# A chunk-band attention and convolution layer on eight cores: new instruction orders, a slot of its own for the sample tile, and paced weight loads

## The edit

The five written orders (TensorE, ScalarE, VectorE, GpSimd, SyncE) are replaced. In the new ones tiles 7 to 12 and 18 to 24 follow one pattern that moves by one tile per period; the first tiles, those around the sample tile and the last ones have irregular orders of their own. The sample tile gets a seventh slot in the rings of keys and values, so that no other tile waits for it. A weight chunk's load also waits for the landing of the third chunk ahead of it (PACE = 3). The scratch of the dynamic DMAs is halved. The number and shapes of the units stay.

```diff
+PACE = 3
...
+def slot(n):
+
+    return RING if n == SAMPLE else ordinal(n) % RING
...
 def earlier_reader(n):
 
-    if n == SAMPLE + 1:
-        return SAMPLE
-    if ordinal(n) < RING:
-        return None
-    return n - 3 if n == SAMPLE + 2 else n - 2
+    p = ordinal(n) - 2
+    return None if n == SAMPLE or p < RING - 2 else p if p < SAMPLE else p + 1
 
...
 PE_ORDER = order("""
-    g_7.1 p_7.1 Pb_10 wo_8 S_9.3 Pa_10 wo_8.1 V_9.1 Pv_10 S_10 Pz_10 Pq_11 Ph_11 S_10.1 V_9.2 V_9.3 Pc_11 g_8 Pk_11 S_10.2 V_10 p_8 st_10 g_8.1 p_8.1 Pb_11 Pa_11 S_10.3 wo_9 wo_9.1 S_11 V_10.1
-    V_10.2 Pv_11 Pq_12 Pz_11 V_10.3 Pk_12 g_9 g_9.1 st_11 S_11.1 p_9 Ph_12 Pc_12 V_11 p_9.1 S_11.2 Pv_12 wo_10 Pb_12 S_11.3 V_11.1 wo_10.1 Pa_12 V_11.2 S_12 Pq_13 Pz_12 S_12.1 Pk_13 V_11.3 Ph_13
...
+    X_0 X_1 X_2 Pq_0 Pq_1 X_3 Pk_0 Pk_1 S_0 Pk_2 S_0.1 Pv_0 S_0.2 Pv_1 Ph_0 Ph_1 V_0 S_0.3 Ph_2 V_0.1 Pc_0 Ph_3 S_1 Pc_1 Pc_2 Pa_0 V_0.2 V_0.3 Pa_1 S_1.1 Pk_3 Pc_3 Pq_2 Pb_0 Pa_2 S_1.2 Pb_1 V_1
+    Pz_0 S_1.3 V_1.1 Pz_1 Pv_2 st_0 S_2 Pq_3 Ph_4 st_1 V_1.2 S_2.1 V_1.3 Pq_4 Pb_2 wo_0 S_2.2 Pa_3 wo_0.1 V_2 Pz_2 S_2.3 V_2.1 Pb_3 S_3 Pc_4 V_2.2 wo_1 st_2 Pv_3 V_2.3 wo_1.1 S_3.1 Pz_3 g_0 g_0.1
...
+    Ph_10 wo_8 S_9.3 wo_8.1 V_9.1 st_9 Pc_10 Pa_10 S_10 Pb_10 Pv_10 V_9.2 V_9.3 Pz_10 Pq_11 g_8 S_10.1 p_8 Pk_11 g_8.1 p_8.1 S_10.2 V_10 Ph_11 wo_9 S_10.3 wo_9.1 V_10.1 st_10 Pc_11 Pa_11 S_11
+    Pb_11 Pv_11 V_10.2 V_10.3 Pz_11 Pq_12 g_9 S_11.1 p_9 Pk_12 g_9.1 p_9.1 S_11.2 V_11 Ph_12 wo_10 S_11.3 wo_10.1 V_11.1 st_11 Pc_12 Pa_12 S_12 Pb_12 Pv_12 V_11.2 V_11.3 Pz_12 Pq_13 g_10 S_12.1
...
 SP_ORDER = order("""
-    x_0 x_2 x_1 L_0 L_1 x_3 L_2 L_3 rel_0 L_4 L_5 L_6 L_7 TQ_0 TQ_0.1 L_8 L_9 TQ_0.2 TQ_0.3 L_10 L_11 TQ_1 TQ_1.1 L_12 L_13 L_14 L_15 TQ_1.2 TQ_1.3 x_4 L_16 TQ_2 L_17 TQ_2.1 Tx_4 L_18 L_19 L_20
...
+    x_0 L_0 x_1 x_2 L_1 x_3 L_2 L_3 rel_0 L_4 L_5 L_6 L_7 L_8 TQ_0 L_9 TQ_0.1 L_10 L_11 TQ_0.2 L_12 TQ_0.3 L_13 x_4 L_14 L_15 TQ_1 L_16 TQ_1.1 L_17 L_18 TQ_1.2 Tx_4 TQ_1.3 L_19 L_20 Ty_0 L_21 TQ_2
+    gain_0 TQ_2.1 L_22 Ty_1 TQ_2.2 L_23 TQ_2.3 L_24 Tm_0 TQ_3 Ty_2 TQ_3.1 Tm_1 TQ_3.2 ystore_0 x_5 Tm_2 TQ_3.3 Tx_5 TQ_4 ystore_1 x_6 Ty_3 TQ_4.1 TQ_4.2 Tx_6 ystore_2 TQ_4.3 x_7 Tm_3 TQ_5 Ty_4
...
-    nc = bass.Bass("TRN2", target_bir_lowering=False, dynamic_dma_scratch_size=4096)
+    nc = bass.Bass("TRN2", target_bir_lowering=False, dynamic_dma_scratch_size=2048)
...
-        KT = sbt("KT", [128, 4, RING * 128], BF16)
-        V = sbt("V", [128, RING, 512], BF16)
+        KT = sbt("KT", [128, 4, (RING + 1) * 128], BF16)
+        V = sbt("V", [128, RING + 1, 512], BF16)
...
 
             if tenant(c) is not None:
                 wait_weights(E, NW - CHUNK_OF[::-1].index(tenant(c)))
+            if c >= PACE > 0:
+                E.wait_ge(s_wst[PLACE[c - PACE]], 16 * PLACE[:c - PACE + 1].count(PLACE[c - PACE]))
             E.e.dma_start(out=place_of(c), in_=wa[128 * c:128 * c + 128, :]).then_inc(s_wst[PLACE[c]], 16)
...
-                    own = 128 * (ordinal(n) % RING)
+                    own = 128 * slot(n)
...
```

More of the change, by code:

```diff
@@ new lines @@
+    Pz_0 S_1.3 V_1.1 Pz_1 Pv_2 st_0 S_2 Pq_3 Ph_4 st_1 V_1.2 S_2.1 V_1.3 Pq_4 Pb_2 wo_0 S_2.2 Pa_3 wo_0.1 V_2 Pz_2 S_2.3 V_2.1 Pb_3 S_3 Pc_4 V_2.2 wo_1 st_2 Pv_3 V_2.3 wo_1.1 S_3.1 Pz_3 g_0 g_0.1
+    p_0 p_0.1 V_3 S_3.2 Pk_4 wo_2 S_3.3 V_3.1 wo_2.1 Pb_4 V_3.2 g_1 p_1 g_1.1 p_1.1 st_3 S_4 Pv_4 Pa_4 g_2 V_3.3 g_2.1 p_2 S_4.1 Pz_4 Pk_5 V_4 S_4.2 Ph_5 Pc_5 p_2.1 Pv_5 Pa_5 V_4.1 S_4.3 Pq_5 wo_3
+    wo_3.1 st_4 V_4.2 S_5 Pb_5 Pz_5 Pq_6 V_4.3 Ph_6 Pv_6 S_5.1 g_3 p_3 V_5 g_3.1 p_3.1 Pk_6 S_5.2 wo_4 wo_4.1 S_5.3 V_5.1 Pc_6 Pb_6 S_6 Pq_7 Pk_7 V_5.2 Ph_7 st_5 V_5.3 g_4 p_4 g_4.1 p_4.1 S_6.1
@@ new lines @@
+    Pc_7 Pb_7 Pa_6 Pa_7 S_6.2 V_6 V_6.1 wo_5 Pz_6 S_6.3 wo_5.1 Pv_7 S_7 Pz_7 V_6.2 st_6 Pq_8 V_6.3 Pk_8 S_7.1 Ph_8 g_5 p_5 g_5.1 p_5.1 S_7.2 wo_6 wo_6.1 S_7.3 V_7 V_7.1 st_7 Pc_8 Pa_8 S_8 Pb_8
+    Pv_8 V_7.2 V_7.3 Pz_8 Pq_9 Pk_9 S_8.1 g_6 Ph_9 S_8.2 V_8 p_6 g_6.1 p_6.1 S_8.3 wo_7 wo_7.1 S_9 V_8.1 st_8 Pc_9 Pa_9 Pb_9 Pv_9 V_8.2 V_8.3 Pz_9 Pq_10 g_7 S_9.1 p_7 Pk_10 g_7.1 p_7.1 S_9.2 V_9
+    Ph_10 wo_8 S_9.3 wo_8.1 V_9.1 st_9 Pc_10 Pa_10 S_10 Pb_10 Pv_10 V_9.2 V_9.3 Pz_10 Pq_11 g_8 S_10.1 p_8 Pk_11 g_8.1 p_8.1 S_10.2 V_10 Ph_11 wo_9 S_10.3 wo_9.1 V_10.1 st_10 Pc_11 Pa_11 S_11
@@ new lines @@
+    Pb_11 Pv_11 V_10.2 V_10.3 Pz_11 Pq_12 g_9 S_11.1 p_9 Pk_12 g_9.1 p_9.1 S_11.2 V_11 Ph_12 wo_10 S_11.3 wo_10.1 V_11.1 st_11 Pc_12 Pa_12 S_12 Pb_12 Pv_12 V_11.2 V_11.3 Pz_12 Pq_13 g_10 S_12.1
+    p_10 g_10.1 Pk_13 p_10.1 Ph_13 S_12.2 V_12 Pc_13 wo_11 S_12.3 V_12.1 wo_11.1 Pv_13 S_13 Pk_14 V_12.2 Pa_13 Pb_13 V_12.3 st_12 S_13.1 Pz_13 g_11 Pq_14 p_11 g_11.1 S_13.2 V_13 p_11.1 Pv_14 wo_12
+    S_13.3 V_13.1 wo_12.1 st_13 V_13.2 Ph_14 S_14 Pc_14 Pa_14 S_14.1 Pb_14 V_13.3 Pq_15 Pz_14 Pk_15 V_14 g_12 S_14.2 p_12 g_12.1 wo_13 S_14.3 p_12.1 wo_13.1 Ph_15 V_14.1 S_15 V_14.2 st_14 Pv_15
@@ new lines @@
+    Pc_15 S_15.1 Pa_15 V_14.3 Pk_16 S_15.2 Pb_15 Pq_16 V_15 S_15.3 g_13 V_15.1 Pz_15 g_13.1 S_16 wo_14 wo_14.1 st_15 Ph_16 p_13 V_15.2 p_13.1 Pv_16 S_16.1 V_15.3 Pc_16 Pa_16 Pq_17 g_14 V_16 g_14.1
+    p_14 wo_15 S_16.2 wo_15.1 Pb_16 V_16.1 Pz_16 Ph_17 Pc_17 p_14.1 Pa_17 S_16.3 Pk_17 Pb_17 Pv_17 Pz_17 S_17 g_15 V_16.2 st_16 V_16.3 p_15 g_15.1 S_17.1 Ph_18 p_15.1 Pk_18 Pq_18 S_17.2 V_17 wo_16
+    st_17 Pc_18 wo_16.1 S_17.3 V_17.1 Pv_18 Pa_18 S_18 V_17.2 Pb_18 Pz_18 V_17.3 Pq_19 g_16 S_18.1 p_16 g_16.1 Pk_19 p_16.1 S_18.2 Ph_19 wo_17 S_18.3 V_18 wo_17.1 V_18.1 st_18 Pc_19 Pa_19 S_19
@@ new lines @@
+    Pb_19 Pv_19 V_18.2 V_18.3 Pz_19 Pq_20 g_17 S_19.1 p_17 Pk_20 g_17.1 p_17.1 S_19.2 V_19 Ph_20 wo_18 S_19.3 wo_18.1 V_19.1 st_19 Pc_20 Pa_20 S_20 Pb_20 Pv_20 V_19.2 V_19.3 Pz_20 Pq_21 g_18
+    S_20.1 p_18 Pk_21 g_18.1 p_18.1 S_20.2 V_20 Ph_21 wo_19 S_20.3 wo_19.1 V_20.1 st_20 Pc_21 Pa_21 S_21 Pb_21 Pv_21 V_20.2 V_20.3 Pz_21 Pq_22 g_19 S_21.1 p_19 Pk_22 g_19.1 p_19.1 S_21.2 V_21
+    Ph_22 wo_20 S_21.3 wo_20.1 V_21.1 st_21 Pc_22 Pa_22 S_22 Pb_22 Pv_22 V_21.2 V_21.3 Pz_22 Pq_23 g_20 S_22.1 p_20 Pk_23 g_20.1 p_20.1 S_22.2 V_22 Ph_23 wo_21 S_22.3 wo_21.1 V_22.1 st_22 Pc_23
@@ new lines @@
+    Pa_23 S_23 Pb_23 Pv_23 V_22.2 V_22.3 Pz_23 Pq_24 g_21 S_23.1 p_21 Pk_24 g_21.1 p_21.1 S_23.2 V_23 Ph_24 wo_22 S_23.3 wo_22.1 V_23.1 st_23 Pc_24 Pa_24 S_24 Pb_24 Pv_24 V_23.2 V_23.3 Pz_24 Pq_25
+    g_22 S_24.1 p_22 Pk_25 g_22.1 p_22.1 S_24.2 V_24 Ph_25 wo_23 S_24.3 wo_23.1 V_24.1 st_24 Pc_25 Pa_25 S_25 Pb_25 Pv_25 V_24.2 V_24.3 Pz_25 Pq_26 g_23 S_25.1 p_23 Pk_26 g_23.1 V_25 S_25.2 st_25
+    p_23.1 Ph_26 Pc_26 S_25.3 wo_24 V_25.1 wo_24.1 S_26 Pv_26 V_25.2 Ph_27 V_25.3 S_26.1 Pc_27 Pa_26 Pk_27 Pb_26 S_26.2 Pz_26 Pv_27 V_26 S_26.3 V_26.1 Pq_27 g_24 g_24.1 S_27 st_26 V_26.2 wo_25
@@ new lines @@
+    p_24 wo_25.1 S_27.1 p_24.1 Pa_27 V_26.3 Ph_28 Pk_28 S_27.2 V_27 Pc_28 Pb_27 V_27.1 Pz_27 S_27.3 Pq_28 g_25 g_25.1 p_25 S_28 p_25.1 wo_26 V_27.2 Pv_28 Pa_28 wo_26.1 V_27.3 S_28.1 st_27 Pb_28
+    Pz_28 S_28.2 Ph_29 Pq_29 S_28.3 Pc_29 g_26 Pk_29 g_26.1 V_28 wo_27 V_28.1 S_29 p_26 p_26.1 wo_27.1 st_28 V_28.2 Pb_29 S_29.1 Pa_29 V_28.3 Pv_29 Ph_30 S_29.2 Pk_30 Pq_30 V_29 S_29.3 g_27 p_27
+    Pz_29 g_27.1 V_29.1 p_27.1 V_29.2 S_30 Pv_30 Pc_30 st_29 S_30.1 V_29.3 wo_28 Pa_30 S_30.2 wo_28.1 V_30 Pk_31 S_30.3 Pb_30 Pq_31 Pz_30 V_30.1 V_30.2 Ph_31 S_31 Pc_31 g_28 p_28 wo_29 S_31.1
@@ L119 @@
+    g_28.1 V_30.3 Pv_31 wo_29.1 S_31.2 p_28.1 V_31 Ph_32 Pa_31 Pc_32 st_30 S_31.3 Pk_32 V_31.1 Pq_32 Pb_31 S_32 Pz_31 V_31.2 Pb_32 S_32.1 V_31.3 st_31 Pv_32 wo_30 S_32.2 wo_30.1 g_29 S_32.3 V_32
+    p_29 V_32.1 Pa_32 Pz_32 g_29.1 p_29.1 V_32.2 V_32.3 wo_31 st_32 wo_31.1 g_30 p_30 g_30.1 p_30.1 wo_32 wo_32.1 g_31 g_31.1 p_31 p_31.1 g_32 p_32 g_32.1 p_32.1
 """)
 ACT_ORDER = order("""
-    sqx_0 scx_0 sqx_1 sqx_2 scx_1 scx_2 W_1 W_3 W_5 W_7 sqx_3 scx_3 W_9 W_11 q_0 W_13 W_15 q_1 k_0 q_2 W_17 e_0 e_0.1 W_19 k_1 e_0.2 e_0.3 W_21 q_3 k_2 W_23 W_25 k_3 W_27 e_0.4 e_0.5 e_0.6 e_0.7
@@ L144 @@
-    k_31 e_30.4 e_30.5 sqa_29 sqf_27 e_30.6 e_30.7 q_31 sqm_28 z_30 e_31 scm_28 vf_31 e_31.1 h_31 sqx_32 sqc_30 scx_32 a_31 e_31.2 e_31.3 e_31.4 e_31.5 sqm_29 k_32 q_32 sqa_30 e_31.6 t_28 e_31.7
-    h_32 scm_29 e_32 e_32.1 e_32.2 e_32.3 z_31 vf_32 t_28.1 sqc_31 e_32.4 e_32.5 sqf_28 sqa_31 e_32.6 e_32.7 t_29 a_32 sqm_30 z_32 scm_30 t_29.1 sqc_32 sqa_32 sqm_31 scm_31 sqf_29 t_30 sqm_32
-    t_30.1 scm_32 sqf_30 t_31 t_31.1 sqf_31 t_32 t_32.1 sqf_32
+    sqx_0 scx_0 W_1 W_3 sqx_1 sqx_2 scx_1 scx_2 W_5 W_7 sqx_3 W_9 W_11 scx_3 q_0 W_13 W_15 q_1 k_0 W_17 W_19 k_1 e_0 W_21 e_0.1 k_2 W_23 W_25 e_0.2 W_27 e_0.3 W_29 W_31 W_33 h_0 e_0.4 e_0.5 W_35
@@ new lines @@
+    W_37 W_39 e_0.6 h_1 h_2 e_0.7 W_41 h_3 W_43 W_45 W_47 W_49 W_51 e_1 a_0 e_1.1 a_1 sqx_4 k_3 W_53 W_55 e_1.2 scx_4 e_1.3 W_57 W_59 q_2 W_61 W_63 e_1.4 a_2 e_1.5 W_65 z_0 sqa_0 e_1.6 e_1.7 z_1
+    sqc_0 W_67 e_2 e_2.1 sqc_1 h_4 q_3 W_69 W_71 e_2.2 q_4 e_2.3 sqa_1 W_73 W_75 a_3 e_2.4 e_2.5 z_2 e_2.6 e_2.7 W_77 sqm_0 sqc_2 e_3 scm_0 W_79 e_3.1 W_81 e_3.2 z_3 sqa_2 sqm_1 t_0 e_3.3 t_0.1
```

(52 more changed lines are left out.)

110 lines of the change are left out of this document (23 added, 87 removed).

## The program it belongs to

```python
def prompt_layer(x, p, ...):
    xn = rmsnorm(x, norm_in)
    h, bg, cg, zc, q, k, v, za = project_in(xn, w_in)          # 8 parts of 512 columns
    u = cg * h
    yc = bg * short_conv(u_ext, conv_w, S) * jax.nn.silu(zc)   # 3 causal taps
    # 8 heads of 64; a query's chunk of 64 sees its own chunk and the 8 before it
    ya = band_attention(qc, k_band, v_band, rel, valid, rel_bias).reshape(B, S, D_ATT)
    ya = ya * jax.nn.silu(za)
    x = x + concatenate([rmsnorm(yc), rmsnorm(ya)]) @ w_out
    x = x + sigmoid(rmsnorm(x) @ w_ple_gate) * (p @ w_ple_proj)
    return x, k_state, v_state, conv_state                     # then a final rmsnorm of x
# sample_layer: the same, with 512 cached keys and values per stream in place of earlier chunks
```

## Baseline

| what | value |
|---|---|
| time, median of 3 runs | 941.33 us |
| profiled execution, its own time | 950.39 us |
| span of that execution's slowest core (core 5) | 949.4 us |
| spans of the 8 cores | 928.5 to 949.4 us |
| PE / DVE / ACT / POOL busy, share of the span | 92% / 70% / 62% / 27% |
| PE idle, 0 to 150 us | 29.5 us |
| PE idle, 150 to 900 us | 26.4 us |
| PE idle, 900 us to the end | 15.7 us |
| transpose of P, issue to landing, whole run | 4.1 us |
| weight chunk, issue to landing | 8.0 to 13.0 us |

### Profiler output for the unedited kernel

One profiled execution on the slowest core, in us unless ns is written; L12 is line 12 of the kernel. 1 busy time (PEld: TensorE's weight loads), 2 busy tenths in 40 slices (PEclk: granted clock), 3 DMA queues, 4 the chain that ended last, 5 costly groups with the idle time before them and its releaser, 6 DMA issues.

```text
span 949.4 us, 33952 instructions; the slowest of 8 cores (928.5 to 949.4 us)
## 1 busy us (share of the span) xinstructions
PE 877.9 (92%) x12992; PEld 623.4 (66%) x12992; DVE 664.3 (70%) x1265; ACT 588.2 (62%) x1175; POOL 253.0 (27%) x435
## 2 busy tenths in 40 slices
...
GB/s 273 293 281 261 213 139 162 135 107 105 104 128 141 120 113 128 95 130 135 155 162 103 126 113 131 120 100 141 128 95 112 144 103 112 173 130 155 102 84 103
DMA packets 271152, 134.22 MB, mean 141 GB/s; under 512 B 249360, under 2 KB 257808, under 8 KB 267792
## 3 DMA queue, kind: packets, MB, share of 16 engines
...
## 4 chain that ended last, share of the span: by engine, by line
PE 54%; DMA 18%; DVE 9%; issue 7%; ACT 6%; SPq 2%; POOL 2%; DVEq 0%; ACTq 0%; POOLq 0%
PE bk L435 23%; PE bk L531 7%; PE bk L430 7%; DMA PT<-Pe 6%; PE bk L521 4%; PE bk L518 4%; DMA late<-late 4%; PE scores L470 3%; DMA xr<-xa 3%; PE pv L498 3%; ACT Pe L655 2%; DMA ya<-xr 2%; DVE nm L835 2%; PE scores L478 2%; PE bk L541 2%
## 5 line engine op out<-in xcount | busy, mean ns | idle before, releaser
L435 PE MATMUL bk<-xsT,Win 128*128 128x128 bf16 x6336 | 380.1, 220 | 12.8 <-issue 7.7
L435 PEld LDWEIGHTS bk<-xsT,Win 128*128 128x128 bf16 x6336 | 361.4, 98 | 29.4 <-issue 16.8
L655 ACT ACTIVATE Pe<-scores,nm 128x640 bf16<-128x640 f32 (+4 forms) x264 | 199.7, 758 | 132.2 <-DVE nm L835 119.0
L835 DVE TENSOR_REDUCE nm<-scores 128x1 f32<-128x640 f32 (+4 forms) x264 | 200.3, 777 | 69.7 <-PE scores L478 67.8
L531 PE MATMUL bk<-Wg,late 128*128 128x512 bf16 x528 | 126.6, 386 | 7.8 <-DMA late<-late 7.8
L430 PE MATMUL bk<-Win,xsT 128*128 128x512 bf16 x528 | 124.1, 379 | 2.1 <-DVE st L854 1.0
L983 POOL TENSOR_TENSOR xr<-xr,gt 128x512 f32<-128x512 f32 x66 | 85.7, 1302 | 146.5 <-DVE gt L879 146.4
L946 POOL TENSOR_TENSOR st<-st,cst 128x1 f32<-128x1 f32 x99 | 23.4, 236 | 332.1 <-ACT late L661 150.4
L531 PEld LDWEIGHTS bk<-Wg,late 128*128 128x128 bf16 x528 | 49.1, 99 | 64.6 <-issue 13.6
L430 PEld LDWEIGHTS bk<-Win,xsT 128*128 128x128 bf16 x528 | 48.5, 98 | 54.7 <-issue 2.9
L521 PE MATMUL bk<-Wout,yaT 128*128 128x512 bf16 x264 | 69.5, 387 | 6.0 <-DMA yaT<-yb 6.0
...
## 6 DMA issues: line engine op xcount, KB each, us to landing
...
Wg<-wa SPq DMA_DIRECT2D x8, 1024.0 KB, 13.0
...
```

What stands on the lines that cost most here:

```text
L435: i = T_.matmul(bank[:, 128 * j:128 * j + 128], lhsT=Win[:, d, f:f + 128], rhs=X[:, d, :], start=(d == 0), stop=(d == 7), skip_group_check ...
L655: S_.activation(out=Pe[:, j % 2, lo // 128:5, e, :], in_=scores_ps[:, e, lo:640].rearrange("p (b k) -> p b k", k=128), func=AF.Exp, bias=n ...
L835: V_.tensor_reduce(out=nm[:, n % 2, h:h + 1], in_=scores_ps[:, e, keys_from(n):640], axis=mybir.AxisListType.X, op=ALU.max, negate=True).t ...
```

## A guess before measuring

TensorE was taken to bound the kernel, so only idle time could go: 5 to 6 us in periodic stretches, 1 around the sample tile, 2 in the first 100 us, 0 at the end; 941.3 - 8 = 933 us, range 921 to 946.

## Measured

Faster: a run takes 2.9% less time than it did.

The changed kernel takes 914.26 us (median of 4 runs, 912.85 to 915.89) against 941.20 us before (939.55 to 943.34): a ratio of 0.9713, 95% interval 0.9688 to 0.9739, or 27 us less. The profiled execution took 915.89 us, its slowest core (core 3) 914.8 us.

A forecast was written before the change was run, and what follows sets the result against it.

The forecast's parts named there:

- TensorE bounds the kernel, an order can win back idle time only: Whole kernel: TensorE is busy 96.81 of 100 us in a plain steady stretch; about 26 us idle between 150 and 900 us.
- Most of the waits go where the order is periodic, and I count on half, 5 to 6 us: Tiles 7 to 12 and 18 to 24: about 340 us holding 11 us of idle time, of which half should go.
- The other tiles keep irregular orders, and around the sample tile I count 1 us: Tiles outside the periodic stretches: orders stay irregular, with a gain of 1 us counted around the sample tile.
- 2 us in the ramp, by shorter transposes of P from the pacing: First 100 us, 25.5 us idle: fewer weight chunks in flight should shorten the transposes of P between them, gaining 2 us.
- The last 50 us stay: Last 50 us, 16 us idle: a chain from norm to transpose to product stays, gaining 0 us.
- The way to the other side: Waits for landings block the queue issuing x loads and transposes: 9 us lost, steady gain 3 us, 947 us; slower 0.23.

## Afterwards

### Why the prediction was wrong

The forecast was 933 us (921 to 946), faster; the kernel became faster by 27 us, from 941.2 to 914.3, which lies 7 us below the range. Below, the ramp is the work up to the first scores of tile 5 (about 158 us), the periodic stretches are tiles 7 to 12 and 18 to 24, and the lag at a point of TensorE's list is the time that it is reached less the time that the units ahead of it take without a wait.

**The main cause.** The new order of the tiles from 5 on is worth about 21 us: with the old order up to tile 5 and the new one behind it the kernel took 925.15 us, 0.978 of the kernel before (947.14 us on that chip). In those tiles TensorE used to arrive too early at what it needed, and now each unit stands farther behind its inputs. Mean over eight cores, its gaps of over 0.15 us between 150 and 860 us were 24.1 us before: 6.1 for transposes of P, 5.2 for transposes of the normed x ahead of the gate, 2.2 for exponentials ahead of scores, 2.2 for transposes of y, 8.5 for everything else, such as evictions by VectorE, transposes of the first normed x and the sample tile's caches. They are 7.3 us now: 2.1, 1.1, 0.6, 2.8 and 0.7. The transposes themselves are as long as before (P 4.1 and 4.3 us over the whole run); only the distance to them grew. For P the distance was taken away again: with two value products of tiles 5 to 15 and 18 to 31 moved about 3.6 us ahead, and nothing else changed, the waits of prompt tiles for transposes of P rose from 1.8 to 28.8 us over the whole run and the time to 954.6 us, 1.0084 of before. So this distance is needed for the gain. For the other inputs, which hold 13 of the 17 us of gaps that went, the same is read from the traces and not varied.

**"TensorE bounds the kernel, an order can win back idle time only": right in the main.** Its busy time fell by 7 us (877.9 to 870.7), its idle time by 27 (71.5 to 44.1 on the slowest cores, whose spans are 949.4 and 914.8 us). About 3 us of the 7 go with the granted clock, 0.982 and 0.985 on these cores (an estimate: 0.018 of 949.4 less 0.015 of 914.8).

**"Most of the waits go where the order is periodic, and I count on half, 5 to 6 us": right.** The two periodic stretches held 15.8 us of lag and lost 7.2 of them, nearly half.

**"The other tiles keep irregular orders, and around the sample tile I count 1 us": this step failed.** It took a pattern that repeats for the reason of the gain, and put the irregular tiles at nearly nothing. The new irregular orders gained 15 us between tiles 5 and 32 outside the periodic stretches, 6.7 of them around the sample tile (tiles 13 to 17) and 5.4 from tile 25 to 32. On the slowest core TensorE does not stand still at all from 600 to 800 us, and the scores of tile 25 begin at 689. From there the lag grows by 0.42 us a tile, no more than in the second periodic stretch (0.44). So the irregular list is no worse here than the regular one.

**"2 us in the ramp, by shorter transposes of P from the pacing": wrong in size and in cause.** The ramp's order is worth about 6 us (0.9777 of before with the old order up to tile 5 and the new one behind it, 0.9713 with the new one throughout). The pacing is worth nothing: without it the ratio to before is 0.9711, and with it and the old orders 1.0018. The transposes of P in the ramp took 6.7 us before and 7.0 after on the slowest cores. What the new ramp lacks are gaps of TensorE in which it waited for nothing that the profile shows, 6.0 us together between 50 and 150 us (mean of eight cores) in the kernel before and 0.2 after, and with them waits for P, exponentials and casts of 5.7 us, now 0.4. The first 50 us got worse by 2.6 us of gaps (12.8 to 15.4). The granted clock follows: time lost to the lower level of 1.2 GHz, from 50 to 150 us, went from 3.2 to 1.1 us, and in the first 50 us from 4.1 to 5.6.

**"The last 50 us stay": nearly so.** From the scores of tile 32 to the end the lag grows by 17.3 us, where it grew by 19.3.

**The way to the other side**, a queue blocked by the wait for a landing, did not come about: over the eight cores the last weight chunk landed at 114 to 122 us before and at 109 to 113 us after.

**What stays open.** What the ramp's order alone brings without the rest was not measured: a list with the new order up to tile 5 and the old one behind it took 946.40 and 953.04 us against 947.14, as it lost the ramp's lead again where the two orders meet. How the 21 us split between the evictions and the transposes is known from the traces only; only the distance to the transposes of P was varied. The gaps explain 17 of the 21 us. The sample tile's slot was varied only together with the pacing and the scratch, under the old orders, where all three made no difference; whether the slot matters under the new orders is not shown.
